# The opening phase of a decoder kernel: when the first weights are loaded and split, and how many k-tiles the products stay behind the turned input tiles

## The chip, the cores and the metric

The kernel runs on one core of a Trainium2 chip. The metric is the device time of one execution in microseconds (us). TensorE (PE) has two rows in a profile, one for matmuls (PE) and one for its weight loads (PEld). VectorE is DVE, ScalarE is ACT, GpSimd is POOL, and SyncE (SP) only issues transfers here.

## The reference, cut to what matters

One layer of a hybrid decoder for a prompt group (512 tokens and 16 meta tokens) and a sample group (8 sequences of 8 tokens) that share all weights:

```
h = rmsnorm(x, norm1_w)                       # x: 592 tokens x 2048
proj = h @ w_in                               # w_in: 2048 x 8208
... gated delta-rule heads (8) and HGRN2 heads (8) on columns of proj ...
x = x + mix @ w_out
x = x + relu(rmsnorm(x, norm2_w) @ w_up)^2 @ w_down
y = rmsnorm(x, final_norm_w)
```

The change touches only the first two lines: the norm of x, and the first of the 65 column tiles of `proj` (the gate columns `b` and `a`, at 4 * GK).

## The kernel before, in words

All 592 tokens (64 sample, 16 meta, 512 prompt) stand side by side on the free axis, the 2048 features on partitions in 16 k-tiles of 128. Each column tile of a projection (128 output features) is a product over the 16 k-tiles. Precision is kept by splitting each operand into a high and a low part: `w_hi` and `w_lo` of the weights, `h_hi` and `h_lo` of the activations, and three products hi\*hi, hi\*lo, lo\*hi per k-tile, each in two halves of 296 tokens. So a k-tile is six matmuls (`ktile`, line 925). Weights come in units of 8 k-tiles (512 KB): `w_raw` is loaded by SP into one of four places (`load`, line 515), ACT makes `w_hi` (`hi`, line 1353), DVE makes `w_lo` as the difference (`lo`, line 1808). The first column tile is units 0 and 1.

In the opening phase x arrives token-major in `x_tok`, in four quarters of 512 features (`load_x`, lines 507 to 509; quarter q holds k-tiles 4q to 4q+3). For every k-tile k:

- PE turns it: `turn_x(k)` is one transpose of 80 tokens (line 955) and four of 128 (line 958) into two banks of `mx`. The two pairs of banks alternate, so `turn_x(k)` waits until tile k-2 has been copied out.
- DVE copies it to `xT` (lines 1828 and 1829), and then makes `h_lo` of tile k-1 (line 1815). At two values of k it also makes a unit's `w_lo`.
- ACT makes `h_hi` of tile k (line 1381), and at two values of k a unit's `w_hi`. In between it squares pieces of `x_tok` for the norm (`dump`, line 1374), 20 in all, spread over the 16 steps.
- PE multiplies: `start_k(j)` is the k-tile j of the first column tile. It waits for `h_hi` and `h_lo` of tile j, and for j = 0 and j = 8 for the unit's `w_lo`.

The order of all of this is written out by hand, one in-order stream for each engine, with semaphores between them. On PE the loop does `turn_x(k)` and then `start_k(k - 7)`. After the loop DVE sums the squares (line 1835), makes `w_lo` of unit 2, and makes `diag` (line 1839, stored over `x_tok`). PE waits for `diag`, spreads the norm factors over the partitions (lines 978 and 980), and goes on with unit 2 of the projection. Below, "w0" and "w1" are the weights of units 0 and 1, and "x0" to "x3" the quarters of x.

Of the kernel before, what the change touches and what calls it, by code (L numbers as in the profile page):

```python
# [30 lines left out]
KT = D // P  # L31
# [17 lines left out]
UK = 8  # L49
# [88 lines left out]
def w0(c):  # L138

    return 0 if c == 0 else T0 + P * (c - 1)  # L140
# [75 lines left out]
def hymba_kernel(nc, io):  # L216
    ctx = ExitStack()
    with ctx:
# [175 lines left out]
        def mains(t):  # L394
            return main[t % 2][:, :, 0:HALF]
# [106 lines left out]
        def _(sp):  # L502
            xs, xm, xp = io["x_sample"].rearrange("b t d -> (b t) d"), io["meta_tokens"], io["x_prompt"][0]

            def load_x(q):
                cols = slice(512 * q, 512 * q + 512)
                sp.dma_start(x_tok[0:NS, 0, cols], xs[:, cols]).then_inc(s_x[q], 16)
                sp.dma_start(x_tok[NS:T0, 0, cols], xm[:, cols]).then_inc(s_x[q], 16)
                sp.dma_start(x_tok[:, 1:NW, cols], xp[:, cols].rearrange("(c p) d -> p c d", p=P)).then_inc(s_x[q], 16)

            def load(src, unit, ring):

                if not isinstance(unit, int) or unit >= RAW:
                    sp.wait_ge(s_lo, unit - RAW + 1)
                sp.dma_start(w_raw[:, ring], src).then_inc(s_w[ring], 16)

            for q in range(4):
                load_x(q)
                if q % 2:
                    j = q // 2  # L520
                    load(w_in[:, UK * j:UK * j + UK, 4 * GK:4 * GK + P], j, j)

# [377 lines left out]
        def bank(i, a, n, rows=P):  # L900
            return mx[0:rows, i, a:a + n]
# [15 lines left out]
        def _(pe):  # L917
            mm = pe.matmul

            def ktile(out, ring, k, kx, first, last_, width=HALF):  # L920

                n = 0
                for w, x in ((w_hi, h_hi), (w_hi, h_lo), (w_lo, h_hi)):
                    for half in range(2):
                        ins = mm(out[:, half, :], w[:, ring, k, :], x[:, kx, half * width:half * width + width],  # L925
                                 start=first and n == 0, stop=last_ and n == 2)
                    n += 1
                return ins
# [21 lines left out]
            def turn_x(k):  # L950
                pe.wait_ge(s_x[k // 4], 48)
                if k >= 2:
                    cdve.wait(pe, f"x{k - 2}", 0)
                o = 2 * (k % 2)
                pe.transpose(bank(o, 0, T0), x_tok[0:T0, 0, k * P:k * P + P], ident[0:T0, 0:T0])
                for c in range(1, NW):
                    dst = bank(o, w0(c), P) if c < 4 else bank(o + 1, 0, P)
                    ins = pe.transpose(dst, x_tok[:, c, k * P:k * P + P], ident[:, :])
                cpe.done(ins, f"turn{k}")

            def start_k(k):
                if k % UK == 0:
                    pe.wait_ge(s_lo, k // UK + 1)
                pe.wait_ge(s_k_hi, k + 1)
                pe.wait_ge(s_k_lo, k + 1)
                ins = ktile(mains(0), k // UK, k % UK, k, k == 0, k == KT - 1)
                if k % UK == UK - 1:
                    ins.then_inc(s_unit, 1)

            for k in range(KT + 7):  # L970
                if k < KT:
                    turn_x(k)
                if k >= 7:
                    start_k(k - 7)

            cdve.wait(pe, "diag", 0)
            cdve.wait(pe, "x15", 0)
# [366 lines left out]
        def _(act):  # L1344
            A = act.activation

            def hi(u_, ring):

                if isinstance(u_, int):
                    act.wait_ge(s_w[ring], 16 * (u_ // RAW + 1))  # L1350
                    if u_ >= 2:
                        act.wait_ge(s_unit, u_ - 1)
                    A(w_hi[:, ring % 2], w_raw[:, ring], ACT.Copy).then_inc(s_hi, 1)  # L1353
                else:
                    loop, per, base = u_
                    act.wait_ge(s_w[ring], loop * (16 * per // RAW) + 16 * (base // RAW + 1))
                    act.wait_ge(s_unit, loop * per + (base - 1))
                    A(w_hi[:, ring % 2], w_raw[:, ring], ACT.Copy).then_inc(s_hi, 1)
# [8 lines left out]
            def dump(n):  # L1367

                q, c = n // NW, n % NW
                rows = T0 if c == 0 else P  # L1370
                act.wait_ge(s_x[q], 48)
                if n:
                    act.wait_ge(s_dump, n)
                A(main[1][0:rows, 0, :], x_tok[0:rows, c, 512 * q:512 * q + 512], ACT.Square,
                  accum_out=ssq[0:rows, c, q:q + 1]).then_inc(s_dump, 1)
# [3 lines left out]
            for k in range(KT):  # L1379
                cdve.wait(act, f"x{k}", 0)  # L1380
                A(h_hi[:, k, :], xT[:, k, :], ACT.Copy, scale=vecs[:, k:k + 1]).then_inc(s_k_hi, 1)
                if k in (5, 11):
                    hi(k // 6, k // 6)
                while dumped < (k + 1) * 4 * NW // KT:
                    dump(dumped)
                    dumped += 1
# [240 lines left out]
            for v in range(EARLY, 2 * KT):  # L1627
                hi(OUT_U0 + v, (OUT_U0 + v) % RAW)
                for m in range(KT):
                    at_v = last_unit(EARLY + m) + 2  # L1630
                    k = m // 2
# [169 lines left out]
        def _(dve):  # L1801
# [3 lines left out]
            def lo(u_, ring, base=None):  # L1805

                dve.wait_ge(s_hi, u_ + 1)
                TT(w_lo[:, ring % 2], w_raw[:, ring], w_hi[:, ring % 2].bitcast(F32), ALU.subtract).then_inc(s_lo, 1)  # L1808

            def k_lo(src, k, n_, scale=None):  # L1810
                dve.wait_ge(s_k_hi, n_ + 1)
                if scale is None:
                    TT(h_lo[:, k, :], src, h_hi[:, k, :].bitcast(F32), ALU.subtract).then_inc(s_k_lo, 1)
                else:
                    STT(h_lo[:, k, :], src, scale, h_hi[:, k, :].bitcast(F32), ALU.mult, ALU.subtract).then_inc(s_k_lo, 1)
# [8 lines left out]
            for k in range(KT + 1):  # L1824
                if k < KT:
                    cpe.wait(dve, f"turn{k}", 0)
                    o = 2 * (k % 2)
                    dve.tensor_copy(xT[:, k, 0:w0(4)], bank(o, 0, w0(4)))
                    cdve.done(dve.tensor_copy(xT[:, k, w0(4):N], bank(o + 1, 0, P)), f"x{k}")
                if k:  # L1830
                    k_lo(xT[:, k - 1, :], k - 1, k - 1, vecs[:, k - 1:k])
                if k in (6, 12):
                    lo(k // 6 - 1, k // 6 - 1)
            dve.wait_ge(s_dump, 4 * NW)
            cdve.done(dve.tensor_reduce(ssum[:, :], ssq[:, :, :], AX.X, ALU.add), "ssum")
            dve.wait_ge(s_unit, 1)
# [405 lines left out]
            for st in HG_STAGES:  # L2242
# [3 lines left out]
                if st in EARLY_AT:  # L2246
                    q = EARLY_AT[st]
# [42 lines left out]
            for v in range(EARLY, 2 * KT):  # L2290
# [4 lines left out]
                for m in range(KT):  # L2295
                    at_v = last_unit(EARLY + m) + 2
                    k = m // 2
# [211 lines left out]
```

## Time and profile before

| | us |
|---|---|
| median of three runs | 3033.55 |
| lowest and highest | 3029.13, 3034.2 |
| the profiled execution | 3032.3 |
| its span, first to last instruction | 3030.6 |
| PE busy in the span | 2921.8 (96%) |
| DVE busy | 2020.8 (67%) |
| ACT busy | 1189.8 (39%) |
| mean granted TensorE clock | 0.993 of full speed |

The profiled execution's own time is 1.7 us longer than its span: that is what lies outside the first and the last instruction. A timeline row gives the start, the duration, the engine and line, what is written from what, and in brackets how long the engine had been idle before it and what ended that. Consecutive instructions of one kind are merged into one row. The opening phase is the first 46 us.

### The profile page before, as it was taken

To read this page: it belongs to the slowest core of one execution; us is meant where nothing else is said; L and a number is where in the kernel's file an instruction comes from. 1 tells how busy PE (TensorE), PEld (TensorE's weight loads), DVE (VectorE), ACT (ScalarE), POOL (GpSimd) and SP (SyncE) were. 2 spreads that over 40 slices of the span, in tenths; PEclk is the share of its full clock that TensorE was granted. 3 is DMA by queue.
4 is the path that set the end of the run, shared out by engine and by line. 5 is a ranking of instruction groups with operands and counts; after the bars stand their busy time and mean duration, and the time that the engine had idled before them with its cause. 6 is when DMAs were issued, how large, how long until landed. Compare 5 with 4: busy or idle time off the path is not lost.

```text
span 3030.6 us, 52005 instructions
## 1 busy us (share of the span) xinstructions
PE 2921.8 (96%) x21800; PEld 2872.2 (95%) x21800; DVE 2020.8 (67%) x2788; ACT 1189.8 (39%) x1506; POOL 312.7 (10%) x432
## 2 busy tenths in 40 slices
PE   7999999999999999989999999999998999999998
PEld 7999999999998989889989999999998999999998
DVE  5556464736474746564467777777778888788885
ACT  4333333333233333333344444444444444444454
POOL 5111101010101010101210000000000000000111
PEclk9999999999999999999999999999999999999999
DMA  7333573333232434244335444454467666666665
GB/s 214 65 83 75 78 76 69 84 67 85 57 100 52 90 65 84 69 140 139 109 91 160 141 146 156 138 160 140 147 193 238 194 193 198 195 191 195 192 197 181
DMA packets 516474, 397.48 MB, mean 131 GB/s; under 512 B 16960, under 2 KB 484176, under 8 KB 516240
## 3 DMA queue, kind: packets, MB, share of 16 engines
q1 hardware_dynamic: 462272, 268.86, 36.1%
q0 software_dynamic: 22896, 88.43, 7.9%
q10 hardware_dynamic: 31072, 36.85, 4.1%
q8 instruction: 173, 2.83, 0.4%
q14 instruction: 61, 0.50, 0.1%
HBM read 309.72 MB, written 84.37 MB: 130 GB/s over the span
## 4 chain that ended last, share of the span: by engine, by line
PE 83%; DVE 9%; ACT 3%; issue 2%; DMA 1%; POOL 0%; ACTq 0%; DVEq 0%; SPq 0%; POOLq 0%
PE main L1265 39%; PE main L925 26%; PE mx L1265 6%; PE mx L1162 2%; PE mx L1001 1%; PE mx L1065 1%; DVE w_lo L1808 1%; PE mx L1073 1%; PE mx L985 1%; DVE tmp L1916 1%; PE mx L1103 1%; ACT w_hi L1353 1%; ACT tmp L1423 0%; DVE tmp L1940 0%; PE mx L1044 0%
## 5 line engine op out<-in xcount | busy, mean ns | idle before, releaser
L1265 PE MATMUL main<-forms_b,w_hi 128*128 128x288 f32 x3072 | 615.3, 295 | 9.6 <-DVE forms_b L2402 4.9
L1265 PE MATMUL main<-forms_a,w_hi 128*128 128x288 f32 x3072 | 615.6, 296 | 8.4 <-DVE forms_a L2402 4.5
L925 PE MATMUL main<-h_hi,w_hi 128*128 128x296 f32 (+1 forms) x2592 | 609.1, 316 | 14.7 <-DVE h_lo L2171 8.0
L925 PE MATMUL main<-h_lo,w_hi 128*128 128x296 f32 (+1 forms) x2592 | 564.2, 299 | 0.0
L925 PE MATMUL main<-h_hi,w_lo 128*128 128x296 f32 (+1 forms) x2592 | 563.7, 299 | 0.0
L1265 PEld LDWEIGHTS main<-forms_a,w_hi 128*128 128x128 f32 x3072 | 494.9, 189 | 9.5 <-issue 9.2
L1265 PEld LDWEIGHTS main<-forms_b,w_hi 128*128 128x128 f32 x3072 | 493.3, 188 | 11.0 <-issue 5.5
L1265 PE MATMUL main<-forms_a,w_lo 128*128 128x288 f32 x1536 | 455.1, 296 | 0.0
L1265 PE MATMUL main<-forms_b,w_lo 128*128 128x288 f32 x1536 | 452.9, 295 | 0.0
L925 PEld LDWEIGHTS main<-h_hi,w_hi 128*128 128x128 f32 x2592 | 414.2, 190 | 23.8 <-DVE h_lo L2171 8.2
L925 PEld LDWEIGHTS main<-h_lo,w_hi 128*128 128x128 f32 x2592 | 421.5, 189 | 0.0
L925 PEld LDWEIGHTS main<-h_hi,w_lo 128*128 128x128 f32 x2592 | 421.3, 189 | 0.0
L1655 ACT ACTIVATE w_hi<-w_raw 128x1024 fp32r<-128x1024 f32 x256 | 271.3, 1060 | 333.8 <-PE main L1265 225.4
L2349 DVE TENSOR_TENSOR w_lo<-w_raw,w_hi 128x1024 fp32r<-128x1024 f32 x256 | 312.2, 1220 | 65.0 <-PE main L1265 65.0
L1655 ACT ACTIVATE w_hi<-w_sum 128x1024 fp32r<-128x1024 f32 x190 | 201.5, 1060 | 300.4 <-PE main L1265 298.0
L1265 PEld LDWEIGHTS main<-forms_b,w_lo 128*128 128x128 f32 x1536 | 289.8, 189 | 0.0
L1265 PEld LDWEIGHTS main<-forms_a,w_lo 128*128 128x128 f32 x1536 | 289.1, 188 | 0.0
L1808 DVE TENSOR_TENSOR w_lo<-w_raw,w_hi 128x1024 fp32r<-128x1024 f32 x162 | 197.5, 1220 | 124.8 <-ACT w_hi L1353 124.8
L1353 ACT ACTIVATE w_hi<-w_raw 128x1024 fp32r<-128x1024 f32 x162 | 170.7, 1054 | 260.5 <-PE main L925 253.9
L2349 DVE TENSOR_TENSOR w_lo<-w_sum,w_hi 128x1024 fp32r<-128x1024 f32 x190 | 233.9, 1231 | 16.9 <-PE main L1265 16.9
L1265 PE MATMUL mx<-forms_b,w_hi 128*128 128x288 f32 x1024 | 207.0, 296 | 2.6 <-DVE forms_b L2402 1.7
L1265 PEld LDWEIGHTS mx<-forms_b,w_hi 128*128 128x128 f32 x1024 | 164.3, 188 | 3.1 <-issue 3.1
(378 smaller groups left out, 3495.0 us busy)
## 6 DMA issues: line engine op xcount, KB each, us to landing
w_raw<-in_w_in SPq DMA_DIRECT2D x130, 512.0 KB, 8.1
w_raw<-in_w_up SPq DMA_DIRECT2D x128, 512.0 KB, 4.2
w_raw<-in_w_down SPq DMA_DIRECT2D x100, 512.0 KB, 4.4
u_forms<-ub POOLq DMA_DIRECT2D x32, 1152.0 KB, 7.0
z<-x_scratch SPq DMA_DIRECT2D x32, 576.0 KB, 7.4
x_scratch<-z POOLq DMA_DIRECT2D x31, 576.0 KB, 3.1
stage<-u_forms ACTq DMA_DIRECT2D x30, 576.0 KB, 4.0
w_raw<-in_w_out SPq DMA_DIRECT2D x32, 512.0 KB, 4.1
```

Source lines behind the costliest of these rows:

```text
L925: ins = mm(out[:, half, :], w[:, ring, k, :], x[:, kx, half * width:half * width + width], start=first and n == 0, stop=last_ and n == 2)
L985: ins = mm(mx[:, i + half, 0:HALF], ones[:, :], src[:, half * HALF:half * HALF + HALF], start=True, stop=True)
L1001: ins = pe.transpose(mxf[:, 512 * i + n_ * P:512 * i + n_ * P + P], src(c), ident[:, :])
L1065: ins = mm(bank(0, 64 * c, 64), xl[:, c, :], left, start=True, stop=True)
L1073: ins = mm(bank(1, 64 * c, 64), tT[:, c, :], pc[:, c, :], start=True, stop=True)
L1103: ins = mm(bank(i, 0, n_ * P), kdt[:, 0, :], vx[:, 4 * i:4 * i + n_, :], start=True, stop=True)
L1162: ins = mm(bank(i % 2, 64 * c, 64, n_), left, hqq[:, ctok(c):ctok(c) + 64], start=True, stop=True)
L1265: ins = mm(out, w[:, k, :], x[:, kx, :], start=i in (0, 1, 3) and k == 0 and n == 0, stop=k == KP - 1 and n == 2, skip_group_check=True)
L1353: A(w_hi[:, ring % 2], w_raw[:, ring], ACT.Copy).then_inc(s_hi, 1)
L1655: A(hi_slot(u_), src, ACT.Copy).then_inc(s_hi, 1)
L1808: TT(w_lo[:, ring % 2], w_raw[:, ring], w_hi[:, ring % 2].bitcast(F32), ALU.subtract).then_inc(s_lo, 1)
L2349: TT(w_lo[:, u_ % 2], src, hi_slot(u_).bitcast(F32), ALU.subtract).then_inc(s_lo, 1)
```

## The change

Four places are edited.

1. SP issues w0 after x0 and w1 after x2. Before it was w0 after x1 and w1 after x3.
2. On PE the products follow three k-tiles behind the turned tiles. Before it was seven.
3. ACT makes `w_hi` of units 0 and 1 after `h_hi` of tiles 2 and 10. Before it was after tiles 5 and 11.
4. DVE makes `w_lo` of units 0 and 1 in its steps k = 3 and k = 11. Before it was k = 6 and k = 12.

```diff
             for q in range(4):
                 load_x(q)
-                if q % 2:
+                if q % 2 == 0:
                     j = q // 2
                     load(w_in[:, UK * j:UK * j + UK, 4 * GK:4 * GK + P], j, j)
...
-            for k in range(KT + 7):
+            for k in range(KT + 3):
                 if k < KT:
                     turn_x(k)
-                if k >= 7:
-                    start_k(k - 7)
+                if k >= 3:
+                    start_k(k - 3)
...
-                if k in (5, 11):
-                    hi(k // 6, k // 6)
+                if k in (2, 10):
+                    hi(k // UK, k // UK)
...
-                if k in (6, 12):
-                    lo(k // 6 - 1, k // 6 - 1)
+                if k in (3, 11):
+                    lo(k // UK, k // UK)
```

UK is 8 and KT is 16. No instruction is added or dropped on any engine.

On PE, around the first product, before (rows L955 and L958 are one turned tile, the three L925 rows one k-tile of products; the tiles turned here are 5, 6, 7 and 8):

```order
 L955 MATMUL mx<-ident,x_tok 128x80
 L958 MATMUL mx<-ident,x_tok 128x128 x4
 L955 MATMUL mx<-ident,x_tok 128x80
 L958 MATMUL mx<-ident,x_tok 128x128 x4
 L955 MATMUL mx<-ident,x_tok 128x80
 L958 MATMUL mx<-ident,x_tok 128x128 x4
 L925 MATMUL main<-h_hi,w_hi 128x296 x2
 L925 MATMUL main<-h_lo,w_hi 128x296 x2
 L925 MATMUL main<-h_hi,w_lo 128x296 x2
 L955 MATMUL mx<-ident,x_tok 128x80
 L958 MATMUL mx<-ident,x_tok 128x128 x4
```

And the difference at the first product after the change; the tiles turned here are 3, 4 and 5:

```order
 L955 MATMUL mx<-ident,x_tok 128x80
 L958 MATMUL mx<-ident,x_tok 128x128 x4
+L925 MATMUL main<-h_hi,w_hi 128x296 x2
+L925 MATMUL main<-h_lo,w_hi 128x296 x2
+L925 MATMUL main<-h_hi,w_lo 128x296 x2
 L955 MATMUL mx<-ident,x_tok 128x80
 L958 MATMUL mx<-ident,x_tok 128x128 x4
+L925 MATMUL main<-h_hi,w_hi 128x296 x2
+L925 MATMUL main<-h_lo,w_hi 128x296 x2
+L925 MATMUL main<-h_hi,w_lo 128x296 x2
```

The products of tile 0 now stand directly behind turned tile 3, and turned tile 4 behind them. Four k-tiles of products leave the end of the phase, behind turned tile 15.

On DVE, around the second `w_lo` of the phase (L1808; the copies L1828 and L1829 with the h_lo row L1815 are one step), before; the last step shown belongs to tile 13, and the `w_lo` stands at the end of step 12:

```order
 L1828 COPY xT<-mx 128x464
 L1829 COPY xT<-mx 128x128
 L1815 SCALAR_TENSOR_TENSOR h_lo<-xT,vecs_t,h_hi 128x592
 L1808 TENSOR_TENSOR w_lo<-w_raw,w_hi 128x1024
 L1828 COPY xT<-mx 128x464
 L1829 COPY xT<-mx 128x128
```

And the difference at the new place, at the end of step 11:

```order
 L1829 COPY xT<-mx 128x128
 L1815 SCALAR_TENSOR_TENSOR h_lo<-xT,vecs_t,h_hi 128x592
+L1808 TENSOR_TENSOR w_lo<-w_raw,w_hi 128x1024
 L1828 COPY xT<-mx 128x464
 L1829 COPY xT<-mx 128x128
 L1815 SCALAR_TENSOR_TENSOR h_lo<-xT,vecs_t,h_hi 128x592
```

The second `w_lo` moves one step ahead; the first moves three steps ahead, from the end of step 6 to the end of step 3.

## Rows read from the trace of the kernel before

**Rows 1.** The page: shares of the chain that ended last.
```profile
PE 83%; DVE 9%; ACT 3%; issue 2%; DMA 1%; POOL 0%; ACTq 0%; DVEq 0%; SPq 0%; POOLq 0%
```

**Rows 2.** Chain of waits, opening: start us, duration us, what.
```profile
21.74 0.74 DVE h_lo L1815
...
40.45 0.72 ACT main L1374 x2
...
41.97 0.96 ACT w_hi L1353
43.03 1.23 DVE w_lo L1808
44.26 0.78 DVE x_tok L1839
```

**Rows 3.** Timeline, DVE, 17 to 36 us.
```profile
17.12 0.82 DVE L1815 SCALAR_TENSOR_TENSOR h_lo<-xT,vecs_t,h_hi 128x592 fp32r<-128x592 f32 x1
...
22.41 1.26 DVE L1808 TENSOR_TENSOR w_lo<-w_raw,w_hi 128x1024 fp32r<-128x1024 f32 x1
23.59 0.62 DVE L1828 COPY xT<-mx 128x464 f32<-128x464 f32 x1
...
26.59 0.64 DVE L1828 COPY xT<-mx 128x464 f32<-128x464 f32 x1 [1.43 <-PE mx L958]
...
30.26 0.63 DVE L1828 COPY xT<-mx 128x464 f32<-128x464 f32 x1
...
31.75 0.63 DVE L1828 COPY xT<-mx 128x464 f32<-128x464 f32 x1
```

**Rows 4.** Timeline, PE, 23 to 46 us.
```profile
23.72 0.86 PE L925 MATMUL main<-h_hi,w_hi 128*128 128x296 f32 x2 [2.69 <-DVE w_lo L1808]
...
25.36 0.34 PE L955 MATMUL mx<-ident,x_tok 80*128 80x80 f32 x1
25.49 1.06 PE L958 MATMUL mx<-ident,x_tok 128*128 128x128 f32 x4
26.20 0.84 PE L925 MATMUL main<-h_hi,w_hi 128*128 128x296 f32 x2
...
28.48 0.52 PE L925 MATMUL main<-h_hi,w_hi 128*128 128x296 f32 x2
...
29.39 0.23 PE L955 MATMUL mx<-ident,x_tok 80*128 80x80 f32 x1
29.46 0.60 PE L958 MATMUL mx<-ident,x_tok 128*128 128x128 f32 x4
29.82 0.52 PE L925 MATMUL main<-h_hi,w_hi 128*128 128x296 f32 x2
...
45.09 0.45 PE L978 MATMUL mx<-x_tok,ones 128*128 128x80 f32 x2 [0.95 <-DVE x_tok L1839]
```

**Rows 5.** Busy time by stretch: length, five engines (count), granted clock, DMA share, GB/s.
```profile
23.70:28.20 4.50, 4.48 (x20) 4.44 (x21) 3.04 (x6) 3.44 (x9) 3.79 (x12) 0.50 0.66 178
```

**Rows 6.** Timeline, PE, 67 to 73 us.
```profile
67.60 0.54 PE L925 MATMUL main<-h_hi,w_hi 128*128 128x296 f32 x2 [1.34 <-DVE w_lo L1808]
...
69.36 0.86 PE L925 MATMUL main<-h_hi,w_hi 128*128 128x296 f32 x2
...
72.48 0.51 PE L925 MATMUL main<-h_hi,w_hi 128*128 128x296 f32 x2
73.39 0.43 PE L925 MATMUL main<-h_hi,w_hi 128*128 128x296 f32 x2
74.20 0.43 PE L925 MATMUL main<-h_hi,w_hi 128*128 128x296 f32 x2
```

**Rows 7.** Transfers of x1 (issued 3.73 us) and w0 (4.36 us): KB, us to landing.
```profile
x_tok<-in_x_prompt SPq DMA_DIRECT2D x1, 1024.0 KB, 7.8
w_raw<-in_w_in SPq DMA_DIRECT2D x1, 512.0 KB, 10.9
```

**Rows 8.** Timeline, ACT, from 15.9 us.
```profile
15.90 0.78 ACT L1381 ACTIVATE h_hi<-xT,vecs_t 128x592 fp32r<-128x592 f32 x1
```

## The prediction

> **What bounds the kernel now.** I read the page first. The chain that ended last runs through PE for 83% of the span and through DVE for 9% [rows 1], so any time the opening phase gains or loses is passed on to the end unless a later wait takes it up. Then the chain of waits over the first 50 us: up to the norm factors it runs along DVE (copies, `h_lo`, `w_lo`), and its last pieces are two ACT squares, ACT's `w_hi` of unit 2, DVE's `w_lo` of unit 2 and `diag` [rows 2]. PE waits for `diag`, 0.95 us, before it starts the norm product at 45.09 [rows 4]. So DVE paces the phase. One DVE step (two copies and one `h_lo`) is 31.75 - 30.26 = 1.49 us [rows 3]; PE needs less than that at full clock, since a k-tile of products takes 29.39 - 28.48 = 0.91 up to the next turned tile [rows 4], and the next product follows 29.82 - 29.39 = 0.43 behind it: 1.34 in all [rows 4].
>
> The timeline of DVE shows where it loses time. After the first `w_lo` (start 22.41) it copies tile 7, and then tile 8 comes at 26.59 after 1.43 us idle, and from 30.26 the steps are regular [rows 3]. The reason is PE's order: `start_k(0)` waits for this `w_lo` and begins at 23.72 after 2.69 us idle; tile 8 is turned only behind it, and its transposes end at 25.49 + 1.06 = 26.55 [rows 4]. The granted clock is 0.50 from 23.7 to 28.2, that is 1.2 GHz [rows 5]. Before it fell PE had turned one tile per DVE step and had then been idle.
>
> **The change part by part.** No instruction is added. What matters is how many turned tiles DVE has in hand when it has finished a `w_lo` on which PE waits. Before, unit 0 is split in step 6 and `start_k(0)` stands behind turned tile 7: one tile in hand. Unit 1 is split in step 12 and first used behind turned tile 15: PE does not wait at all. After the change unit 0 is split in step 3 and used behind tile 3, unit 1 in step 11 and used behind tile 11. Both times none is in hand: DVE must wait until PE has done a whole k-tile and turned the next tile. And PE waits in turn for DVE's `w_lo`.
>
> Step 1, the stall at unit 0. From the end of `w_lo` as DVE sees it (23.59, the next copy) to the regular step at 30.26 are 6.67 us, in which three steps are done (tiles 7, 8, 9): 6.67 - 3 x 1.49 = 2.20 lost [rows 3]. After the change PE's course behind the `w_lo` is the same, only tile 7's step is missing: 6.67 - 2 x 1.49 = 3.69 lost. The stall moves to about 19 us (the `h_lo` before it starts at 17.12 [rows 3], the `w_lo` 0.74 later [rows 2]) and costs 1.49 more.
>
> Step 2, the stall at unit 1. Before it does not exist; after the change PE is idle from when it has turned tile 11 until DVE has finished what it has in hand, the copies and the `h_lo` of one step and more, and the `w_lo` (1.49 + 0.74 + 1.18, some 3.4 us), longer than the 2.69 behind which the clock was low in rows 4 and 5. I take the same course as at unit 0: 3.69 lost.
>
> Step 3, behind the phase. PE has four k-tiles fewer to multiply behind tile 15, so it is done earlier against DVE's end, while `diag` still comes where DVE and ACT set it. ACT's last squares, `w_hi`, `w_lo` and `diag` form one chain behind the last copy and keep its length [rows 2]. PE's wait of 0.95 [rows 4] grows: four k-tiles of 0.81 (74.20 - 73.39 [rows 6]) are gone from behind tile 15, but the last product also waits for the last `h_lo`; I put the wait at 2.5 to 3. The wait itself costs nothing. But a wait of 1.34 with small transposes behind it is followed in this trace by low-clock rows from 69.36 to 72.48: two k-tiles in 3.12 us, where two at full clock take 1.62 [rows 6]. So the projection's unit 2 pays 1.5, and it is on the path, since nothing but PE decides there.
>
> Sum: 1.49 + 3.69 + 1.5 = 6.7 us slower.
>
> The transfers. w0 goes ahead of x1, w1 ahead of x3. w0 landed at 4.36 + 10.9 = 15.3, x1's large part at 3.73 + 7.8 = 11.5 [rows 7]. With the two exchanged the same bytes are in front of both, so x1 lands by about 15.3 and w0 sooner than 15.3. ACT asks for w0 after `h_hi` of tile 2, at 15.90 + 0.78 = 16.7 [rows 8]; PE asks for x1 behind the first k-tile, at 17.12 + 0.74 + 1.31 + 1.64 = 20.8 (1.31 is `w_lo` start to product, 1.64 product to turned tile [rows 3, 4]). Both are there. w1 is moved forward with about as much as its use, and x3 is first turned in step 12, past 35 us. Cost 0. Cover gone: each us that w0 came later than 16.7 would cost one.
>
> Moving ACT's `w_hi` costs nothing by itself: DVE's `w_lo` at 17.9 finds it done at 17.6 (16.7 and 0.96 for one [rows 2]). Queued behind it on ACT are a square and `h_hi` of tile 3, which DVE needs only after the stall.
>
> Bounds of the stalls, which the trace does not show with nothing in hand. At full clock: product 0.13 after DVE is free, 0.91 to the turned tile, 0.67 for it (29.46 + 0.60 - 29.39 [rows 4]), 0.04 to the copy: 1.75 lost, twice, less the 2.20 of before, is +1.3, and step 3 is then 0. At low clock throughout: 0.13 + 1.64 + 1.19 (26.55 - 25.36) + 0.04 = 3.00, and 2.48 - 1.49 = 0.99 for each of the next two steps (26.20 - 23.72 = 2.48 [rows 4]): 4.98, twice, less 2.20, is +7.8, and step 3 up to half of 4.5 us [rows 5], 2.2: +10.0. I take the middle course because it is the one the trace shows behind the same wait.
>
> The row says that the clock was low behind a wait of 2.69 us [rows 4, 5]. The Trainium skill, page "TensorE: Matmul & The Clock Gate", section "Part 1: The HAM clock gate (the "warmup" mystery)", says that the throttled clock is the default and that activity releases it. By that rule every one of the three gaps is a reason for low clock and the sum is near 6.7; by the gaps alone it would be 1.3. The trace agrees with the rule at 23.72 and at 69.36.
>
> The profiled execution took 3032.3, so the sum is 3032.3 + 6.7 = 3039.0; from the median, 3033.55 + 6.7 = 3040.3. The profiled one lies inside the three runs (3029.13 to 3034.2). I forecast 3039.5, between the two.
>
> **The rivals.** What a measurement of this kernel can tell from no change is about 0.2%, 6.1 us.
>
> A. The clock stays at 2.4 GHz through the new gaps. For: PE idled 0.95 us before the norm product [rows 4] and its products behind it were not slow. Against: the new gaps are three to four times as long. +1.3: 3034.5. This lies within 0.2%.
>
> B. Faster: PE's pile of products behind tile 15 is what holds the phase. Seven k-tiles become three, 4 x 0.81 = 3.2 us sooner, if PE's end, and not `diag`, decided when the norm product starts. The point from which it decides is a PE that ends later than 45.09; it ended 0.95 before [rows 4], and the chain is in DVE and ACT [rows 2]. If in addition turned tile 4 were ready during the stall, the 2.20 of before would go as well. 3031 or, at most, 3028.
>
> C. w0 or x1 comes late, because half of the queue is served in another order than I assume: w0 at 19 instead of under 16.7 adds 2.5 us to the 6.7: 3042.
>
> D. The low clock lasts longer in each stall (the upper bound): +10.0: 3043.
>
> **How the numbers follow.** My forecast, +5 to +8.5 (3037.5 to 3042), 0.62. A 0.15, B 0.04, C 0.05, D 0.14. My forecast lies on both sides of 6.1: I give 0.37 of its 0.62 to slower by over 0.2%. With C and D slower is 0.56; within 0.2% is the other 0.25, A and a little of B, 0.42; faster 0.02. The range reaches down to A and up to D, with the run-to-run width of the median: 3034 to 3044.
>
> **What would show it.** On DVE of the changed kernel: a wait for PE before the copies of tile 4 (near 22 us) and of tile 12, each 1.6 to 3 us, and none before tile 8. On PE: a wait for `w_lo` before the first product at about 19.2, another of over 3 us before the ninth near 36, and 2.5 us or more before the norm product, which starts at 50 instead of 45.1. The granted clock at 0.50 in parts of 18 to 25, 35 to 42 and about 50. It would be wrong if the norm product started before 47, if PE did not wait at the ninth product, or if rows behind the norm product ran at full clock and the end still came 6 us late. An end at 3033 with the norm product at 50 would mean that a later wait takes the loss up; the next wait of PE, 1.34 at 67.60 [rows 6], hangs on work that begins only behind unit 2, so it should not.

## The result and the profile after

The changed kernel is slower. The median of 11 runs is 3038.48 us (3034.78 to 3042.43), that of the kernel before in the same rounds 3030.42 us (3027.89 to 3034.2). The ratio is 1.003 with a 95% interval of 1.0022 to 1.0038, so 0.3% or 8.1 us between the medians. The profiled execution of the changed kernel has a span of 3039.9 us, against 3030.6 before.

The shares of the chain that ended last hardly move (PE 84% and DVE 9%, against [rows 1]). The difference is in the first 60 us. On DVE of the changed kernel (timeline; start, duration, engine and line, what, in brackets the idle time before and what ended it):

```profile
20.59 1.25 DVE L1808 TENSOR_TENSOR w_lo<-w_raw,w_hi 128x1024 fp32r<-128x1024 f32 x1
24.77 0.64 DVE L1828 COPY xT<-mx 128x464 f32<-128x464 f32 x1 [2.92 <-PE mx L958]
...
27.23 0.64 DVE L1828 COPY xT<-mx 128x464 f32<-128x464 f32 x1 [0.89 <-PE mx L958]
...
28.83 0.64 DVE L1828 COPY xT<-mx 128x464 f32<-128x464 f32 x1
...
37.87 1.22 DVE L1808 TENSOR_TENSOR w_lo<-w_raw,w_hi 128x1024 fp32r<-128x1024 f32 x1
42.01 0.64 DVE L1828 COPY xT<-mx 128x464 f32<-128x464 f32 x1 [2.93 <-PE mx L958]
...
44.48 0.64 DVE L1828 COPY xT<-mx 128x464 f32<-128x464 f32 x1 [0.89 <-PE mx L958]
...
46.00 0.64 DVE L1828 COPY xT<-mx 128x464 f32<-128x464 f32 x1
```

Behind each of the two `w_lo` DVE waits twice for turned tiles, 2.9 us and 0.9 us, alike to a hundredth. Before, there was one such place [rows 3], with 1.43 us for tile 8 and 0.59 for tile 9.

On PE of the changed kernel (timeline):

```profile
12.55 0.42 PE L945 MATMUL mx<-ident,conv_rows 96*128 96x96 f32 x1 [12.55 <-POOL seq_rows L672]
...
21.90 0.86 PE L925 MATMUL main<-h_hi,w_hi 128*128 128x296 f32 x2 [4.01 <-DVE w_lo L1808]
...
39.14 0.86 PE L925 MATMUL main<-h_hi,w_hi 128*128 128x296 f32 x2 [3.68 <-DVE w_lo L1808]
...
53.66 0.45 PE L978 MATMUL mx<-x_tok,ones 128*128 128x80 f32 x2 [2.43 <-DVE x_tok L1839]
...
54.79 0.70 PE L925 MATMUL main<-h_hi,w_hi 128*128 128x296 f32 x2
55.29 0.70 PE L925 MATMUL main<-h_lo,w_hi 128*128 128x296 f32 x2
```

The three gaps are there, 4.01, 3.68 and 2.43 us. The norm product starts at 53.66 instead of 45.09 [rows 4]. But the first line is news: PE's very first instruction, the turn of the small vectors, starts at 12.55. In the kernel before it starts at 9.87:

```profile
9.87 0.42 PE L945 MATMUL mx<-ident,conv_rows 96*128 96x96 f32 x1 [9.87 <-DMA vec_rows<-in_final_norm_w]
```

The profile names GpSimd's `seq_rows` as what ended the wait at 12.55, but this instruction waits only for GpSimd's seven small loads and for its first five own steps, the last of which ends at 6.3 us. The last small load was issued at 4.48 us and took 8.0 us, so it landed at 12.5: that is the wait, as in the kernel before.

The granted clock by stretch, changed kernel (length, busy time of PE, PEld, DVE, ACT, POOL with counts, granted clock, DMA share, GB/s):

```profile
22.00:27.00 5.00, 5.00 (x23) 4.95 (x24) 1.58 (x3) 2.29 (x7) 4.09 (x15) 0.50 1.06 307
...
39.00:44.00 5.00, 4.86 (x21) 4.82 (x22) 1.67 (x4) 2.37 (x6) 3.09 (x12) 0.50 0.85 279
...
55.00:58.00 3.00, 3.00 (x14) 3.00 (x13) 1.97 (x3) 0.00 (x0) 1.87 (x3) 0.50 0.66 146
```

PE is busy in all three and runs at 0.50, which is 1.2 GHz: once behind each gap.

The loss up to 61.66 us, where DVE copies the first history rows (51.55 in the kernel before), is 10.1 us, and it has four parts. PE starts 2.68 later. Behind the first `w_lo`, from 20.59 + 1.18 = 21.77 to 28.83 with two steps of 1.49 done, 4.08 are lost against 2.20 before. Behind the second, from 39.05 to 46.00, 3.97 are lost against none. From the start of unit 2 to that copy are 6.87 us (61.66 - 54.79), before 5.33 (51.55 - 46.22, unit 2's start there): 1.54. The sum is 2.68 + 1.88 + 3.97 + 1.54 = 10.07. Then 1.5 comes back: behind PE's next wait the kernel before ran slowly [rows 6], and the changed one does not:

```profile
77.71 0.54 PE L925 MATMUL main<-h_hi,w_hi 128*128 128x296 f32 x2 [1.37 <-DVE w_lo L1808]
...
79.45 0.55 PE L925 MATMUL main<-h_hi,w_hi 128*128 128x296 f32 x2
80.11 0.43 PE L925 MATMUL main<-h_hi,w_lo 128*128 128x296 f32 x2
```

From there on the same PE instructions stand 8.6 to 9.0 us later than before up to 2250 us, 9.4 later behind that, and the span is 9.3 longer. No later wait takes the loss up.

### The profile page after: what moved, and what is told of

The parts are those of the page before. It is cut to its first block, busy times and chain, and to the rows that moved or that the text cites. A ratio compares the mean times of both kernels' runs of the same rounds, so it can differ in the third digit from the quotient of the medians.

```text
span 3039.9 us, 52005 instructions
## 1 busy us (share of the span) xinstructions
PE 2929.0 (96%) x21800; PEld 2880.2 (95%) x21800; DVE 2022.2 (67%) x2788; ACT 1190.6 (39%) x1506; POOL 308.9 (10%) x432
## 4 chain that ended last, share of the span: by engine, by line
PE 84%; DVE 9%; ACT 4%; issue 2%; DMA 1%; POOL 0%; ACTq 0%; DVEq 0%; SPq 0%; POOLq 0%
PE main L1265 39%; PE main L925 26%; PE mx L1265 7%; PE mx L1162 2%; PE mx L1001 1%; PE mx L1065 1%; DVE w_lo L1808 1%; PE mx L1073 1%; PE mx L985 1%; DVE tmp L1916 1%; PE mx L1103 1%; ACT w_hi L1353 1%; ACT tmp L1423 0%; DVE tmp L1940 0%; PE mx L1044 0%
## 5 line engine op out<-in xcount | busy, mean ns | idle before, releaser
L925 PE MATMUL main<-h_hi,w_hi 128*128 128x296 f32 (+1 forms) x2592 | 610.9, 317 | 20.0 <-DVE w_lo L1808 11.8
L925 PE MATMUL main<-h_lo,w_hi 128*128 128x296 f32 (+1 forms) x2592 | 564.6, 299 | 0.0
L925 PE MATMUL main<-h_hi,w_lo 128*128 128x296 f32 (+1 forms) x2592 | 563.9, 299 | 0.0
L925 PEld LDWEIGHTS main<-h_hi,w_hi 128*128 128x128 f32 x2592 | 414.7, 191 | 29.6 <-DVE w_lo L1808 13.0
L925 PEld LDWEIGHTS main<-h_lo,w_hi 128*128 128x128 f32 x2592 | 422.3, 189 | 0.0
L925 PEld LDWEIGHTS main<-h_hi,w_lo 128*128 128x128 f32 x2592 | 421.5, 189 | 0.0
L1808 DVE TENSOR_TENSOR w_lo<-w_raw,w_hi 128x1024 fp32r<-128x1024 f32 x162 | 197.6, 1220 | 124.9 <-ACT w_hi L1353 124.9
```

## The experiments

Two measures are used. The first is the time against the kernel before on the same chip. The second is the length of the phase in a profile, from PE's first instruction (the turn of the small vectors) to the norm product, since the whole time differs by some us between executions of one kernel. Before it is 45.09 - 9.87 = 35.22, after the change 41.11. Where a kernel is said to stand some us behind the kernel before at 78 to 700 us, starts of the same PE instructions are compared, and the 1.5 us that the kernel before lost at 69.36 [rows 6] are in that number: without them each would be 1.5 higher. Each length comes from one profile.

One column of the profile needs care. The granted clock reads 1.00 early in a kernel even where the matmuls take low-clock times. In the kernel under "The order alone", below, the stretch from 20 to 24 us reads 1.00, while pairs of products take 0.84 to 0.86 and 0.69 us there, as in the stretches at 0.50, and not 0.52 to 0.54 and 0.43 to 0.44. Up to the first fall that a profile shows, the durations decide.

**The loads alone.** The kernel before with only this edit:

```diff
-                if q % 2:
+                if q % 2 == 0:
```

> The kernel before with only the order of the loads changed (w0 after x0, w1 after x2); the products stay seven k-tiles behind and the splits stay in steps 5, 6, 11 and 12. In the profile of the changed kernel PE begins at 12.6 us instead of 9.87, because the last of the small vector loads lands late. Theory 1, the earlier w0 delays those small loads: PE's first instruction near 12.6 us, the norm product at 45.1 + 2.7 = 47.8, time about 2.7 us over the kernel before. Rival, the late start is chance of that one execution: first instruction near 9.9, time within 0.5 us of before.

Measured: 3029.77 us against 3029.11, ratio 1.0006 (0.9997 to 1.0015). PE's first instruction:

```profile
13.58 0.42 PE L945 MATMUL mx<-ident,conv_rows 96*128 96x96 f32 x1 [13.58 <-DMA vec_rows<-in_final_norm_w]
```

The start is late by 3.7 us in its profile and the phase nearly as long as before (49.34 - 13.58 = 35.76). The 0.54 more are DVE's wait for tile 9, 0.89 us here and 0.59 before, with low-clock durations on PE up to the third k-tile, and small pieces. From 78 to 700 us the instructions stand 2.8 us behind the kernel before. So the late start goes with the loads' order. The interval of the time holds both 0 and 2.7 us, so the time alone would not tell.

**The order alone.** The changed kernel with the loads of before, undoing the line above.

> The changed kernel with the loads in the order of before; products three k-tiles behind and splits early remain. Theory 1: first PE instruction near 9.9 us, two waits of PE for w_lo of 3.7 to 4 us, DVE losing about 4 us behind each, norm product at 45.1 + 5.9 = 51.0, time 5.5 to 7 us over before, so 2 to 3 us under the changed kernel. Rival, the late start is chance and belongs to no edit: time like the changed kernel's, +8, or a late start here too.

Measured: 3034.38 us against 3029.11, ratio 1.0017 (1.0008 to 1.0026). PE starts at 10.61, the norm product comes at 50.15, so the phase is 39.54 long, 4.3 more than before. It is less than the 5.9 in the changed kernel because the low clock lay otherwise:

```profile
19.91 0.86 PE L925 MATMUL main<-h_hi,w_hi 128*128 128x296 f32 x2 [3.63 <-DVE w_lo L1808]
...
24.50 0.52 PE L925 MATMUL main<-h_hi,w_hi 128*128 128x296 f32 x2
...
36.57 0.54 PE L925 MATMUL main<-h_hi,w_hi 128*128 128x296 f32 x2 [3.83 <-DVE w_lo L1808]
...
38.08 0.84 PE L925 MATMUL main<-h_hi,w_hi 128*128 128x296 f32 x2
```

Behind the first gap the products ran at low-clock times up to 24.0, for 4.1 us instead of 5.6, and DVE's second wait was 0.41 us instead of 0.89. Behind the second gap the first k-tile still ran at full clock, and the low one came with the next: DVE waited 1.94 instead of 2.93, and then 0.89. The time, 5.3 us over before, is a little less than the 5.5 expected, and the rival falls: the start was not late. From 78 to 700 us it stands 5.1 us behind. Where DVE copies the first history rows, ahead of the row at 69.36, the loads alone stand 4.3 us behind the kernel before (55.82 against 51.55) and the order alone 6.6 (58.14); the sum is 10.9 against 10.1 for both together, so the two parts add to within 0.8. The start alone differs by 0.7 between profiles with the loads in the order of before (9.87 to 10.61).

**Four k-tiles behind.** The changed kernel with one tile in hand at each `w_lo`:

```diff
-            for k in range(KT + 3):
+            for k in range(KT + 4):
...
-                if k >= 3:
-                    start_k(k - 3)
+                if k >= 4:
+                    start_k(k - 4)
```

> The changed kernel with products four k-tiles behind the turned tiles instead of three, all else as changed. Theory 1 (what costs is that DVE has no turned tile in hand when PE waits for w_lo): one tile in hand at both splits, each stall loses about 2.2 to 2.6 us of DVE instead of 4.0, so 3 us less than the changed kernel: +5 over before. Rival, the low clock behind the gap sets the loss whatever is in hand: less than 1 us gained on the changed kernel.

Measured: 3033.45 us against 3029.11, ratio 1.0011 (1.0003 to 1.002). The phase is 48.86 - 12.48 = 36.38, 4.7 us shorter than with three. DVE waits only for 0.49 and 0.88 us behind the first `w_lo` and 1.44 behind the second. One tile in hand saved more than the 3 us expected, since the clock was also low for a shorter time, 3.4 us behind each split instead of 6.8. The rival falls.

**Both splits early, all else as before.**

```diff
-                if k in (5, 11):
-                    hi(k // 6, k // 6)
+                if k in (2, 10):
+                    hi((2, 10).index(k), (2, 10).index(k))
...
-                if k in (6, 12):
-                    lo(k // 6 - 1, k // 6 - 1)
+                if k in (3, 11):
+                    lo((3, 11).index(k), (3, 11).index(k))
```

> The kernel before with only ACT's and DVE's splits of units 0 and 1 moved early (after tiles 2 and 10, steps 3 and 11); loads and the distance of seven as before. PE never waits for w_lo. Theory 1 as far as order goes: DVE loses nothing, the norm product comes 2.2 us earlier, time -2.2. Rival, the clock: PE turns one tile per step, the granted clock is low when the products begin, and DVE still waits 1.5 to 2 us for turned tiles 8 and 9: time -0.2 to -1.

Measured: 3026.84 us against 3029.11, ratio 0.9993 (0.9984 to 1.0002), which is not clear of no change. The profile is clearer. The phase is 42.98 - 9.96 = 33.02, shorter by 2.20, just what DVE lost before at tile 8:

```profile
42.98 0.45 PE L978 MATMUL mx<-x_tok,ones 128*128 128x80 f32 x2 [0.94 <-DVE x_tok L1839]
```

DVE waits for no turned tile after the first. The clock was low from 20.4 to 23.8 us here too, behind an idle time of PE of 1.97 us, but PE had turned tiles in hand, so DVE did not notice. The rival, that the low clock keeps DVE waiting, falls for this order.

**Fillers in the gaps.** The changed kernel with matmuls whose result nobody reads:

```diff
+            def filler(n):
+                for _ in range(n):
+                    mm(main[1][:, 1, 0:P], ones[:, :], ones[:, :], start=True, stop=True)
...
                 if k < KT:
                     turn_x(k)
+                if k in (3, 11):
+                    filler(28)
...
+            filler(20)
             cdve.wait(pe, "diag", 0)
```

> The changed kernel with extra matmuls of ones by ones (128x128), whose result nobody reads, put on PE into its three gaps: 28 before the products of tile 0, 28 before those of tile 8, 20 before the norm product. Theory 1 with the clock: the gaps stay as waits of DVE, but the granted clock stays at 1.00, so DVE loses 1.75 behind each w_lo instead of 4.0, and unit 2 runs at full clock: at 700 us the kernel stands about 4.5 + 1.5 = 6 us before the changed kernel, some 2.7 us behind the kernel before; time +3. Rival, order alone makes the loss and the clock is a bystander: no gain, or a loss of the fillers' own time.

Measured: 3043.89 us against 3029.32, ratio 1.0042 (1.0029 to 1.0054). It does not answer the question. Each of them stands in the timeline as two matmuls; the first 28 are 56 matmuls and 7.10 us, 0.25 us each, longer than the gap of 4.0; so PE came late to its products and DVE waited 4.64 and 3.62 us for them. It was run again with fewer:

```diff
-                    filler(28)
+                    filler(13)
...
-            filler(20)
+            filler(8)
```

> The changed kernel with fewer of the extra matmuls in its three gaps, 13, 13 and 8 instead of 28, 28 and 20: each took 0.25 us before, and so 28 of them outlasted the gaps of 4.0 and 3.7 us. They now take 3.3, 3.3 and 2 us and fit. Theory 1 with the clock: granted clock 1.00 behind all three gaps, DVE loses about 1.75 behind each w_lo instead of 4.0, unit 2 at full clock; at 700 us the kernel stands 5 to 6 us before the changed kernel; time +3 over before. Rival, order alone makes the loss: like the changed kernel, +8.

Measured: 3030.57 us against 3028.77, ratio 1.0005 (0.9996 to 1.0014). PE of this kernel around the two splits and at the norm product (L972 are the fillers, L985 the norm product):

```profile
17.53 3.07 PE L972 MATMUL main<-ones 128*128 128x128 f32 x26
21.79 0.54 PE L925 MATMUL main<-h_hi,w_hi 128*128 128x296 f32 x2 [1.19 <-DVE w_lo L1815]
...
32.56 3.07 PE L972 MATMUL main<-ones 128*128 128x128 f32 x26
36.86 0.54 PE L925 MATMUL main<-h_hi,w_hi 128*128 128x296 f32 x2 [1.23 <-DVE w_lo L1815]
...
49.13 0.45 PE L985 MATMUL mx<-x_tok,ones 128*128 128x80 f32 x2 [0.64 <-DVE x_tok L1846]
```

DVE's wait behind each of the two `w_lo` (L1835 is its copy here):

```profile
23.43 0.64 DVE L1835 COPY xT<-mx 128x464 f32<-128x464 f32 x1 [1.69 <-PE mx L958]
...
38.50 0.64 DVE L1835 COPY xT<-mx 128x464 f32<-128x464 f32 x1 [1.69 <-PE mx L958]
```

The first two of the stretches that ran at 0.50 in the changed kernel:

```profile
22.00:27.00 5.00, 5.00 (x42) 5.00 (x42) 3.57 (x8) 3.42 (x8) 4.20 (x13) 1.00 1.11 310
...
39.00:44.00 5.00, 5.00 (x42) 4.86 (x40) 5.00 (x12) 4.37 (x10) 4.29 (x12) 1.00 0.78 232
```

The first product comes as late behind PE's first instruction as without the fillers (9.34 and 9.35 us), but the clock is 1.00 from 17.5 to 58 us, DVE waits 1.69 us behind each `w_lo` instead of 2.9 and 0.9, and the phase is 49.13 - 12.45 = 36.68. That is 1.46 longer than in the kernel before; the prediction's full-clock bound was 1.3. The copy of the history rows comes at 55.61, where the changed kernel had 61.66: some 6.0 us go with the low clock. This is the largest part of the change's price. The interval of the time holds 0 and 3, so the time alone does not tell the 1.8 us measured from the 3 expected; against the rival, +8, it does.

**Splits further ahead of their use.** The changed kernel with three k-tiles of distance and early loads, but:

```diff
-                if k in (2, 10):
-                    hi(k // UK, k // UK)
+                if k in (0, 8):
+                    hi((0, 8).index(k), (0, 8).index(k))
...
-                if k in (3, 11):
-                    lo(k // UK, k // UK)
+                if k in (1, 9):
+                    lo((1, 9).index(k), (1, 9).index(k))
```

> The changed kernel (loads early, products three k-tiles behind) with the splits moved a further two or so steps ahead of their use: w_hi after tiles 0 and 8, w_lo in DVE's steps 1 and 9, so two turned tiles are in hand when the products of tiles 0 and 8 can begin. Theory 1: PE finds w_lo ready and neither engine waits for the other: no stall, DVE's phase 4.3 us shorter than the kernel before behind the same start, but the start is late by 2.7; time within 1 us of before. Rival, what costs is the short distance of three as such (PE always waits for DVE's last h_lo): time still 4 us or more over before.

Measured: 3029.35 us against 3029.32, ratio 1.0 (0.9991 to 1.0009). The phase is 46.09 - 12.54 = 33.55, and the start 2.67 late. No product runs at low clock: from 17.6 to 1300 us the granted clock is 1.00, and only the first turned tiles take the 1.06 us that they take in every kernel. The time came as expected, but two readings did not. The phase is 1.67 us shorter than before and not 4.3, and PE did not find `w_lo` ready: it waited 1.03 us for it before the first product, and 1.24 us for `h_hi` before the ninth. DVE waited for no turned tile, and that is what counts. The rival falls: a distance of three costs little if the split does not come right before its first use. Against the early splits above the late start is left, and 0.5 us of the phase, whose cause is open. As PE's gap was short here too, this kernel does not tell the tiles in hand from the clock; the fillers do.

**What makes the start late.** Three more kernels, each the kernel before with one more load of 512 KB behind x0 into weight place 3 (and unit 3's load waits for it):

```diff
+                if unit == 3:
+                    sp.wait_ge(s_extra, 16)
...
                 load_x(q)
+                if q == 0:
+                    sp.dma_start(..., w_in[:, 0:2, 0:512]).then_inc(s_extra, 16)
```

The first takes rows of 2 KB from `w_in`, the second `w_in[:, 0:8, 0:P]`, rows of 512 bytes as w0 has, and the third rows of 2 KB from x, `xp[0:256, 0:512]`.

> The kernel before with one extra load of 512 KB in rows of 2 KB behind x0, into weight place 3, which unit 3 later overwrites (nobody reads it). Only PE's first instruction is looked at. Theory 1 (the small vector loads are held up by the many 512-byte rows of w0): first instruction near 9.9 to 10.6 us as before. Rival, any load beyond x0 in this slot holds them up: 12 us or later.

> The same extra load of 512 KB in the same slot, but in rows of 512 bytes as w0 has them. Theory 1: PE's first instruction at 12.5 to 13.6 us as in the changed kernel. Rival, it is not the rows' size: near that of the kernel with the wide rows.

> The kernel before with an extra load of 512 KB in rows of 2 KB in the same slot behind x0 as the two extra loads tried so far, but read from x_prompt instead of w_in. The extra loads from w_in made PE start at 12.2 (2 KB rows) and 13.4 us (512-byte rows), so the rows' size is not what decides. Theory 2, reads from w_in are slow ones: first PE instruction near 9.9 to 10.6 us here, and no fall of the moved GB/s between 7 and 9 us. Rival, any load between x0 and x1 holds the small vector loads up: 12 us or later.

Measured, one profile each: PE's first instruction at 12.16 us, 13.35 us and 10.84 us. (The times, 3033.86, 3031.47 and 3036.28 us, are single runs and are not used.) My first explanation, the small rows, falls: wide rows of `w_in` do it as well, if 1.2 us less. The stretch from 7 to 9 us of five kernels, in the order before, changed, extra wide, extra narrow, extra from x (the last number is GB/s):

```profile
7.00:9.00 2.00, 0.00 (x0) 0.00 (x0) 0.00 (x0) 0.00 (x0) 1.65 (x6) 1.00 0.99 294
```
```profile
7.00:9.00 2.00, 0.00 (x0) 0.00 (x0) 0.00 (x0) 0.00 (x0) 1.65 (x6) 1.00 0.94 164
```
```profile
7.00:9.00 2.00, 0.00 (x0) 0.00 (x0) 0.00 (x0) 0.00 (x0) 1.65 (x6) 1.00 1.03 160
```
```profile
7.00:9.00 2.00, 0.00 (x0) 0.00 (x0) 0.00 (x0) 0.00 (x0) 1.65 (x6) 1.00 1.06 114
```
```profile
7.00:9.00 2.00, 0.00 (x0) 0.00 (x0) 0.00 (x0) 0.00 (x0) 1.65 (x6) 1.00 0.90 268
```

The DMA engines are busy in all five, but where rows of `w_in` are being read so early they move 114 to 164 GB/s instead of 268 to 294. The last of GpSimd's small vector loads, issued at 4.5 us in every kernel, needs longer for it, before, changed, and extra from x:

```profile
vec_rows<-in_final_norm_w POOLq DMA_DIRECT2D x1, 8.0 KB, 5.4
```
```profile
vec_rows<-in_final_norm_w POOLq DMA_DIRECT2D x1, 8.0 KB, 8.0
```
```profile
vec_rows<-in_final_norm_w POOLq DMA_DIRECT2D x1, 8.0 KB, 6.3
```

It was held up 2.6 us, and PE waits for it before anything else. That the low rate is what holds it up is argued from these five profiles, one of each kernel, and not shown by itself. The Trainium skill, page "DMA: Bandwidth & Descriptors", section "Issuing engines are not separate DMA queues", says that transfers started by different engines run on the same 16 DMA engines and interleave. The trace agrees: with w0 issued by SP at 2.54 instead of 4.36, the load issued by GpSimd at 4.5 took 8.0 us instead of 5.4. Why reads of `w_in` are slow here is open. Its rows lie 32.8 KB apart (8208 columns of 4 bytes) and those of x 8 KB, but nothing was run on that alone. The load from x differs in one more way: it reads a part of what x0 has just read. That PE starts late by 1.0 us with the load from x as well is just outside what the kernels with the loads of before show (9.87 to 10.61 in five profiles), so some of it may be the bytes. It also lies just outside the 9.9 to 10.6 us expected.

**Two versions meant to be faster.** The early splits with loads and distance as before, and in addition the norm chain ahead of unit 2's split:

```diff
-            hi(2, 2)
             cdve.wait(act, "ssum", 0)
...
             cact.done(A(ssum[:, :], ssum[:, :], ACT.Exp, scale=-0.5), "exp")
+            hi(2, 2)
...
-            dve.wait_ge(s_unit, 1)
-            lo(2, 2)
             cact.wait(dve, "exp", 0)
             cdve.done(TT(diag[:, :, :], ident[:, :].unsqueeze(1).to_broadcast([P, NW, P]),
                          ssum[:, :].unsqueeze(2).to_broadcast([P, NW, P]), ALU.mult), "diag")
+            dve.wait_ge(s_unit, 1)
+            lo(2, 2)
```

> The kernel before with the splits of units 0 and 1 early (steps 2 and 10 of ACT, 3 and 11 of DVE), distance seven and loads as before, and at the end of the phase ACT's w_hi and DVE's w_lo of unit 2 moved behind the norm chain: ACT does ln and exp first, DVE makes diag first. In the kernel before w_lo of unit 2 (43.03 to 44.26) stands between exp (43.35) and diag. Theory: the norm product comes 1 us sooner than with the early splits alone (42.98 there), and unit 2 starts when w_lo is ready, about 1.2 us sooner; 3.5 us under the kernel before. Rival: unit 2 then waits for w_lo and nothing is gained on the early splits alone (-2.1).

> The same with the products five k-tiles behind instead of seven. If PE's pile of products at the end matters once the norm chain is shorter, this gains up to 0.8 us on distance seven; if the early start of products keeps the clock up, up to 1.5. Rival: distance is indifferent as long as PE never waits for w_lo: within 1 us of distance seven.

Measured: distance seven 3025.87 us against 3028.68, ratio 0.999 (0.9982 to 0.9999); distance five 3027.22, ratio 0.9995 (0.9986 to 1.0004). The norm product of the first, with no idle before it:

```profile
42.48 0.34 PE L978 MATMUL mx<-x_tok,ones 128*128 128x80 f32 x2
42.66 1.10 PE L980 MATMUL mx<-x_tok,ones 128*128 128x128 f32 x8
43.66 0.54 PE L925 MATMUL main<-h_hi,w_hi 128*128 128x296 f32 x2
```

PE starts at 10.61 there, so the phase is 31.87, another 1.15 shorter than with the early splits alone, and unit 2 starts directly behind the norm product. The rival falls: unit 2 does not wait for `w_lo`. Now PE's own pile of products is what ends the phase, if only just: `diag` is done at 42.12, 0.36 us ahead. With distance five PE waits 1.05 us for `diag` again and the phase is 32.17, with 0.32 us of DVE's wait for a turned tile in it. The distance is indifferent within what was measured. The first version is the only one whose interval lies under 1, by 0.1%, some 2.8 us where 3.5 were expected; going by the two ratios it is some 12 us under the changed kernel.

## Why the prediction was right or wrong

It forecast slower, 3039.5 us (3034 to 3044), and 3038.48 came. The sum was 6.7 us; the medians differ by 8.1 and the profiled spans by 9.3. That the forecast time was met to 1.0 us is in part luck: the sum was 1.4 too small, and the kernel before ran at 3030.42 beside the changed one, where the forecast had started from 3032.3 and 3033.55.

- **What paces the phase.** Right: DVE's chain with ACT's tail sets the norm product. With the early splits the phase became shorter by just DVE's 2.20.
- **Step 1, the stall at unit 0.** Forecast 3.69 lost instead of 2.20, measured 4.08. It was mis-sized by 0.4, because the clock stayed at 0.50 through the second k-tile and part of the third, where I had taken the course of before. The place was right: the first product was forecast at 19.2 and came at 21.90, which is 19.2 and the late start.
- **Step 2, the stall at unit 1.** Forecast 3.69, measured 3.97. PE's gap was forecast at some 3.4 us and was 3.68.
- **Step 3, low clock in unit 2.** Forecast a wait of 2.5 to 3 and 1.5 us more; the wait was 2.43 and the price 1.54.
- **The transfers.** "Cost 0" was wrong, and this is the step that failed: a term of 2.7 us put at nothing. The check was made for the loads that move, w0 and x1, and both were in time. It was not made for what shares the DMA engines with them: GpSimd's small vector loads land 2.6 us later, and PE starts 2.68 later. The kernels with early w0 began at 12.45 to 13.62 us (six profiles), those without at 9.87 to 10.61 (five).
- **What was not in the sum.** The kernel before paid 1.5 us for low clock at 69.36, and I used that row as a price without asking whether the changed kernel would pay it again. It did not in the profiled execution. This error and the one above have opposite signs, and that they nearly cancel is luck: 6.7 + 2.7 - 1.5 is 7.9, and 0.7 of the mis-sized steps make the 8.6 of the profile.
- **The bounds.** The full-clock bound, +1.3, is what the fillers showed, +1.46. The upper one, +10.0 with the clock low throughout, was not reached.
- **The rivals.** A (the clock stays high) is refuted by the three stretches at 0.50, and its price was shown by keeping the clock full with the fillers. B (PE's pile holds the phase) is refuted: PE waited for `diag` for longer. C asked whether w0 or x1 would be late. They were not, but its kin, another load, was. D (low clock throughout) was not seen.

The chances: 0.56 for slower by over 0.2%. The measured interval, 0.22% to 0.38%, lies wholly on that side.

## What to carry to other kernels

Where two in-order engines feed each other, count the items in hand at the point where one prepares something for the other: with none in hand both stand still, and a third price follows when TensorE's clock falls behind the gap. It went with 6.0 of the 10.1 us lost here. When a load is moved forward, look at the small loads of other queues that are under way then, above all those the first instruction waits for. And do the piece on which a wait hangs early enough, here the splits, before shortening the distance to its use.

## What the runs showed of the hardware

- The clock was low behind gaps of 4.01, 3.68 and 2.43 us in which PE had nothing to do. No gap of that length is needed. In the kernel with the extra load from x, PE turned a tile every 1.49 us, with idle times of 0.83 and 0.79 us between, and the clock was low from 18.6 to 28.9 us:

```profile
16.92 0.60 PE L963 MATMUL mx<-ident,x_tok 128*128 128x128 f32 x4
18.31 0.26 PE L960 MATMUL mx<-ident,x_tok 80*128 80x80 f32 x1 [0.79 <-DVE xT L1834]
...
19.96 1.06 PE L963 MATMUL mx<-ident,x_tok 128*128 128x128 f32 x4
```

- Matmuls without a use, 13, 13 and 8 in the gaps, kept the clock at full speed.
- A matmul of 128x128 f32 by f32 took 0.23 to 0.25 us in the stream, as two records (13 of them are 26 records and 3.07 us, 28 are 56 records and 6.42 or 7.10 us).
- From 7 to 9 us, with rows of `w_in` being read, 114 to 164 GB/s moved with all DMA engines busy, and 268 to 294 without.
- The clock elsewhere in the kernel differs between executions too. In the stretch where the projection gives way to the MLP the granted clock of the profiled executions was, before and changed:

```profile
2270.00:2320.00 50.00, 35.45 (x242) 34.02 (x243) 46.06 (x49) 23.82 (x19) 1.45 (x2) 0.97 0.83 269
```
```profile
2270.00:2320.00 50.00, 39.42 (x235) 38.02 (x234) 42.62 (x48) 26.40 (x21) 1.77 (x2) 0.83 0.89 291
```

Between 2250 and 2400 us, where nothing was edited, the distance to the kernel before changes by between -3.0 and +0.8 us in the kernels of this document; that the clock alone does this is not shown. So differences of one us in the opening phase are seen in a profile's stretches, where the medians of 11 runs, which spread over 3.5 to 10 us, do not show them.
